# A recurrence written as a pipeline over tiles, a choice among 64 pairs, and a last stage with fewer dots and a second queue

### What is the reference?

```
def frame_step(state, inp):
    r_t, w_t, k_t, v_t, kk_t, a_t = inp
    sa = einsum('bhij,bhj->bhi', state, -kk_t)
    state = (state * w_t[:, :, None, :] + sa[..., None] * (kk_t * a_t)[:, :, None, :]
             + v_t[..., None] * k_t[:, :, None, :])
    return state, einsum('bhij,bhj->bhi', state, r_t)
```

```
s = einsum('thpd,hpkd->thpk', q, sub_keys)
top_s, top_i = top_k(s, 16)
cand_s = top_s[:, :, 0, :, None] + top_s[:, :, 1, None, :]
best_s, best_pos = top_k(cand_s.reshape(t, 8, 256), 16)
gate = softmax(best_s)
h = gelu(einsum('thkd,td->thk', u_table[idx], xb))
return einsum('thk,thkd->td', gate * h, v_table[idx])
```

### What was edited?

The recurrence is written out as five passes instead of a loop of four. A pass does the products and levels of tile `it` and, between them, the state steps and outputs of tile `it - 1`; the last pass has these alone. `KR`, the token-major copies, `A`'s query part and `U` have two buffers, the slices of B, C and V are read where they lie, and the two halves of W are added in one instruction. ACT, not DVE, copies the slices of `KR`. The product with the masked values moves to a pass's end.

The choice takes the top 16 of both sides in its first half, for all heads. The second half pairs them: of the 256 pairs of ranks (a, b) it keeps 64 in four strips, which hold every pair with (a + 1)(b + 1) at most 16, and finds a and b back by arithmetic on the position. Sixteen of the 80 dots of `peer_output` move into `peer_hidden`, four of them into the choices and twelve into the last rows; the 64 that are left are spread over 110 rows. In `peer_output` the loads of `hbuf` and `gbuf` go from SP's queue to ACT's.

```diff
@@ recurrence, the matrix engine: the stages became functions of a tile, called in this order @@
-            with pe.Fori(0, TT) as it:
...
+            for it in range(TT + 1):
+                new, old = it < TT, it >= 1
+                if new:
+                    turn(it)
+                if old:
+                    state_w(it - 1, 0)
+                for h in range(H2 if new else 0):
+                    products(it, h)
+                if old:
+                    state_sa(it - 1, 0)
+                for h in range(H2, HEADS if new else H2):
+                    products(it, h)
+                if old:
+                    state_ds(it - 1, 0)
+                if new:
+                    level_y(it, 0)
+                if old:
+                    state_w(it - 1, 1)
+                if new:
+                    level_tu(it, 0)
+                if old:
+                    state_sa(it - 1, 1)
+                if new:
+                    level_y(it, 1)
+                if old:
+                    state_ds(it - 1, 1)
+                if new:
+                    level_tu(it, 1)
+                if old:
+                    outputs(it - 1)
+                for l in range(2, LEVELS if new else 2):
+                    level_y(it, l)
+                    level_tu(it, l)
+                if new:
+                    masked_values(it)
@@ recurrence, ACT @@
+            keys_and_queries(0)
+            for it in range(TT + 1):
+                if it < TT:
+                    token_majors(it)
+                if it >= 1:
+                    solved(it - 1, 0)
+                    solved(it - 1, 1)
+                    outputs(it - 1)
+                if it + 1 < TT:
+                    keys_and_queries(it + 1)
+                if it < TT:
+                    masked_values(it)
@@ recurrence, DVE @@
-                for out, x in ((KR[:, :, 0, :], w.kk), (KR[:, :, 1, :], w.r), (B[:], w.b), (C[:], w.k), (Vs[:], w.v)):
-                    nc.vector.tensor_copy(out, x[:, :, toks]).then_inc(s_["slices"], 1)
...
+            for it in range(TT + 1):
+                new, old = it < TT, it >= 1
+                if old:
+                    state_w(it - 1, 0)
+                for h in range(HEADS if new else 0):
+                    read_products(it, h)
+                if old:
+                    state_next(it - 1, 0)
+                if new:
+                    first_inverses(it)
+                    read_y(it, 0)
+                if old:
+                    state_w(it - 1, 1)
+                if new:
+                    read_tu(it, 0)
+                    read_y(it, 1)
+                if old:
+                    state_next(it - 1, 1)
...
@@ -2323,8 +2453,11 @@
-CHOOSE_DOTS = {2: (4, 9), 3: (4, 9), 4: (1, 3, 5, 7, 9), 5: (1, 3, 5, 7, 9), 6: (1, 3, 5, 7, 9), 7: (1, 3, 5, 7, 9)}
-EARLY_DOTS = 48
+CHOOSE_DOTS = {2: (2, 5, 8), 3: (2, 5, 8), 4: (1, 3, 5, 7, 8, 9), 5: (1, 3, 5, 7, 8, 9), 6: (1, 3, 5, 7, 9),
+               7: (1, 3, 5, 7, 9)}
+EARLY_DOTS = 64
+PAIRS = 64
+STRIPS = ((0, 1, 16), (1, 3, 8), (4, 4, 4), (8, 8, 1))
@@ choose(n, half, r) @@
-                top = scores[:, tt, half * HEADS:(half + 1) * HEADS, :]
...
+                if half == 0:
+                    for side in range(2):
+                        some = [side * HEADS + a for a in range(HEADS)]
+                        top = scores[:, tt]
+                        every(HEADS, lambda a: nc.vector.max(val[:, some[a], 0:8], top[:, some[a], :]))
+                        step(5 * side)
...
+                    return
...
+                for a0, rows, width in STRIPS:
+                    ins = nc.vector.tensor_tensor(
+                        cand[:, :, at:at + rows * width].rearrange("p h (a b) -> p h a b", b=width),
...
+                link(nc.vector.tensor_scalar(a_, parts[:, 0], -1.0, 0.0, ALU.add, ALU.max))
+                link(nc.vector.scalar_tensor_tensor(out=a_, in0=parts[:, 1], scalar=-6.0, in1=a_, op0=ALU.add, op1=ALU.max))
...
                 for side, out in enumerate((i_, j_)):
...
+                    link(nc.vector.tensor_tensor(eq[:], ranks[:, side].unsqueeze(3).to_broadcast([P, HEADS, K, K]), iota16,
+                                                 ALU.is_equal))
+                    step(6 + 2 * side)
+                    link(nc.vector.tensor_tensor(eq[:], eq[:], sides[:, side].unsqueeze(2).to_broadcast([P, HEADS, K, K]),
+                                                 ALU.mult))
+                    step(7 + 2 * side)
+                    link(nc.vector.tensor_reduce(out[:, (n - 1) % 2], eq[:], AX.X, ALU.add))
@@ the twelve last rows of peer_hidden, DVE @@
                     row(r)
                     r += 1
+                    sparse.dot(dve, next(dots))
@@ dot_rows @@
-        if r % 6 != 5 and s < SLOTS_EACH:
+        if r * 7 // 12 != (r - 1) * 7 // 12 and s < SLOTS_EACH:
@@ peer_output, SP @@
             for r in range(KEYS):
-                if r + RING < KEYS:
-                    sp.wait_ge(gated, r + 1)
-                    sparse.load_row(sp, hbuf, gbuf, r + RING)
                 m.stream.load_after(sp, "v", r)
@@ peer_output, ACT @@
                 rounded(r + 1)
+                if r + RING < KEYS:
+                    sparse.load_row(act, hbuf, gbuf, r + RING)
                 m.stream.done(act, "v", r)
                 m.stream.high(act, "v", r)
```

More of the change, by code:

```diff
@@ L1964, in _, with outputs @@
+                    out = m.ps[rows, DS_AT, f * DH:(f + 1) * DH]
+                    cols = slice(h * DH, (h + 1) * DH)
+                    nc.tensor.matmul(out, Ct[chunk(c), it % 2, cols], Vt[chunk(c), it % 2, cols], start=True, stop=False)
+                    last = nc.tensor.matmul(out, Bt[chunk(c), it % 2, cols], SA[chunk(c), h, :], start=False, stop=True)
+                last.then_inc(ds_done, 1)
+            def outputs(it):
                 for h in range(HEADS):
                     rows, f = heads_of(h)
-                    out = m.ps[rows, 4, f * P:(f + 1) * P]
@@ L1972, in _ @@
-                    last = nc.tensor.matmul(out, Vt[:, h * DH:(h + 1) * DH], A[:, h, 3, :], start=False, stop=True)
-                last.then_inc(s_["yo_done"], 1)
+                        nc.tensor.matmul(m.ps[rows, YO_AT, f * P + DH * c:f * P + DH * c + DH], S[rows, (2 * it + c) % 3, f, :],
+                                         KR[rows, it % 2, f, 1, chunk(c)], start=False, stop=False, skip_group_check=True)
+                    last = nc.tensor.matmul(out, Vt[:, it % 2, h * DH:(h + 1) * DH], by_queries(it, h, 1),
+                                            start=False, stop=True)
@@ new lines, in solved, with outputs @@
+            def solved(it, c):
+                act.wait_ge(sa_done, it * 2 + c + 1)
+                if c == 0 and it >= 1:
+                    act.wait_ge(yo_done, it)
+                nc.scalar.mul(SA[chunk(c), :, :].rearrange("p h d -> p (h d)"), m.ps[chunk(c), SA_AT, :], -1.0
+                              ).then_inc(sa_read, 1)
+            def outputs(it):
+                act.wait_ge(yo_done, it + 1)
+                nc.scalar.copy(yr[:, :, tokens(it)], m.ps[:, YO_AT, :].rearrange("p (f t) -> p f t", f=F)
+                               ).then_inc(yo_read, 1)
@@ L1995, in _ @@
[L1995 to L2011 removed]
+            link = Chain(dve, chain_s)
@@ new lines, in _ @@
+            nc.vector.memset(S[:, 0], 0.0).then_inc(s_next, 1)
+            for it in range(TT + 1):
[16 more added lines that the diff above has]
+                    state_next(it - 1, 1)
+                for l in range(1, LEVELS if new else 1):
+                    if l >= 2:
+                        read_y(it, l)
+                    read_tu(it, l)
@@ new lines, in choose @@
+                step(3)
+                every(HEADS, lambda a: nc.vector.max_index(pos[:, a, 8:16], best[:, a, 8:16], crest[:, a, :]))
+                gates_out = sparse.gate[:].rearrange("p (h k) -> p h k", k=K) if n == 0 else g_[:, (n - 1) % 2]
+                nc.vector.tensor_tensor(gates_out, best[:], best[:, :, 0:1].to_broadcast([P, HEADS, K]), ALU.subtract
+                                        ).then_inc(diffed, 1)
+                for k, bits in enumerate((3, 2)):
+                    ins = nc.vector.tensor_scalar(part[:, k], pos[:], bits, None, ALU.logical_shift_right)
@@ new lines, in choose @@
+                nc.vector.tensor_copy(whole[:, 0], pos[:])
+                link(ins)
+                link(nc.vector.tensor_copy(parts[:], part[:]))
+                step(4)
+                p_, a_, b_ = whole[:, 0], ranks[:, 0], ranks[:, 1]
+                link(nc.vector.tensor_scalar(a_, parts[:, 0], -1.0, 0.0, ALU.add, ALU.max))
+                link(nc.vector.scalar_tensor_tensor(out=a_, in0=parts[:, 1], scalar=-6.0, in1=a_, op0=ALU.add, op1=ALU.max))
+                link(nc.vector.scalar_tensor_tensor(out=a_, in0=p_, scalar=-48.0, in1=a_, op0=ALU.add, op1=ALU.max))
@@ new lines, in choose @@
+                for k, (_, _, width) in enumerate(STRIPS):
```

(6 more changed lines are left out.)

409 lines of the change are left out of this document (212 added, 197 removed).

### Where does the old version spend its time?

One profiled execution on the slowest core, in us unless ns is written; L12 is line 12 of the kernel. 1 busy time (PEld: TensorE's weight loads), 2 busy tenths in 40 slices (PEclk: granted clock), 3 DMA queues, 4 the chain that ended last, 5 costly groups with the idle time before them and its releaser, 6 DMA issues. The chain is left out here.

```text
span 3279.5 us, 39268 instructions
## 1 busy us (share of the span) xinstructions
PE 2862.3 (87%) x14455; PEld 2325.5 (71%) x14455; DVE 2112.1 (64%) x3648; ACT 1240.4 (38%) x1690; POOL 410.4 (13%) x374
## 2 busy tenths in 40 slices
PE   7988879999939998588868799989998989989897
PEld 2875557777728765477746589989998976766686
DVE  2247338887842256644434418999988658888887
ACT  2248337777732255200012333333333333333332
POOL 0000010000010001000000000100010035555521
PEclk9999979999969999777768899999998999999999
DMA  7350459999922312100003325667776799999996
GB/s 260 97 205 10 146 224 369 375 380 364 367 99 77 90 39 74 49 1 0 0 0 116 92 82 163 209 193 226 236 236 184 218 350 384 397 376 397 381 352 240
DMA packets 374543, 660.68 MB, mean 201 GB/s; under 512 B 121184, under 2 KB 269920, under 8 KB 353504
## 3 DMA queue, kind: packets, MB, share of 16 engines
q1 hardware_dynamic: 230176, 466.48, 40.7%
q0 software_dynamic: 45792, 166.74, 13.7%
q10 hardware_dynamic: 98400, 25.17, 3.4%
HBM read 571.28 MB, written 87.03 MB: 201 GB/s over the span
## 5 line engine op out<-in xcount | busy, mean ns | idle before, releaser
L169 DVE TENSOR_TENSOR w_low<-raw,w_high 128x1024 fp32r<-128x1024 f32 x362 | 442.8, 1223 | 505.5 <-ACT w_high L160 503.1
L160 ACT CAST w_high<-raw 128x1024 fp32r<-128x1024 f32 x362 | 378.8, 1046 | 481.2 <-PE ps L324 469.4
L322 PE MATMUL ps<-x_high,w_high 128*128 128x384 f32 (+1 forms) x1456 | 524.9, 360 | 16.9 <-DVE x_low L2309 11.3
L324 PE MATMUL ps<-x_high,w_low 128*128 128x384 f32 (+1 forms) x1456 | 515.5, 354 | 0.0
L323 PE MATMUL ps<-x_low,w_high 128*128 128x384 f32 (+1 forms) x1456 | 515.3, 354 | 0.0
L266 DVE TENSOR_TENSOR wide_low<-wide_raw,wide_high 128x2048 fp32r<-128x2048 f32 x138 | 313.8, 2289 | 96.6 <-ACT wide_high L259 96.0
L2354 POOL DMA_INDIRECT sp_rows<-in_u_rows,sp_flat x128 | 186.7, 1458 | 1413.1 <-DVE sp_flat L2630 765.3
L322 PE MATMUL ps<-w_high,po_both_high 128*128 128x512 f32 x768 | 311.1, 405 | 52.5 <-DVE po_both_low L2815 52.5
L322 PEld LDWEIGHTS ps<-x_high,w_high 128*128 128x128 f32 x1456 | 275.3, 189 | 53.0 <-issue 35.9
L323 PE MATMUL ps<-w_low,po_both_high 128*128 128x512 f32 x768 | 305.1, 397 | 0.0
L324 PE MATMUL ps<-w_high,po_both_low 128*128 128x512 f32 x768 | 304.9, 397 | 0.0
(11 more groups left out here) (515 smaller groups left out, 5027.0 us busy)
## 6 DMA issues: line engine op xcount, KB each, us to landing
wide_raw<-in_w_experts SPq DMA_DIRECT2D x138, 1024.0 KB, 7.5
raw<-in_u SPq DMA_DIRECT2D x128, 512.0 KB, 3.9
raw<-in_v SPq DMA_DIRECT2D x128, 512.0 KB, 6.9
ada_raw<-in_ada_w SPq DMA_DIRECT2D x24, 1024.0 KB, 6.5
hbuf<-ph_h SPq DMA_DIRECT2D x128, 192.0 KB, 4.3
gbuf<-ph_staged ACTq DMA_DIRECT2D x6, 4096.0 KB, 34.4
xT<-hbuf SPq DMA_DIRECT2D x128, 192.0 KB, 7.7
xT<-gbuf SPq DMA_DIRECT2D x128, 192.0 KB, 8.2
```

The lines of the kernel that those rows point to most:

```text
L160: self.m.nc.scalar.copy(self.m.w_high[:, n % AHEAD, :], self.m.raw[:, n % RAW, :]).then_inc(self.m.high_done, 1)
L169: self.m.nc.vector.tensor_tensor(self.m.w_low[:, n % AHEAD, :], self.m.raw[:, n % RAW, :], self.m.w_high[:, n % AHEAD, :].bitcast(F32), AL ...
L322: nc.tensor.matmul(out, w[0], a[0], start=start, stop=False, **more)
L324: return nc.tensor.matmul(out, w[1], a[0], start=False, stop=stop, **more)
```

### How fast was the old version?

| | |
|---|---|
| three runs, us | 3281.95, 3290.4, 3298.74 (median 3290.4) |
| profiled execution, us | 3281.23; its span 3279.5 |
| busy in the span | PE 2862.3 us (87%), DVE 2112.1 (64%), ACT 1240.4 (38%), POOL 410.4 (13%) |
| recurrence | 1370.7 to 1684.9 us of the span |
| `peer_hidden` | 1968 to 2651 us |
| `peer_output` | 2651 to 3279.5 us |

### Faster or slower?

The edit saved 3.0% of the run time.

The changed kernel takes **3190.9 us** (median of 4 runs, 3184.1 to 3196.8) beside 3289.4 of the kernel before in the same session (4 runs, 3282.0 to 3298.7): a ratio of 0.970, 95% interval 0.966 to 0.973, some 98 us less. The prediction said 3203, in a range from 3168 to 3246.

What follows compares the result with a forecast made beforehand. No engine bounds the recurrence; PE and DVE load `peer_hidden`; DMA, then PE, bounds `peer_output`. Recurrence -55, choice -9, stores +7 and last stage -30 sum to -87: from 3290.4 to 3203 us, range 3168 to 3246.

Steps and rivals of the forecast that it cites:

- a term that was put at nothing: Output stage: moving the `hbuf` and `gbuf` loads to ACT's queue was counted as worth nothing.
- Recurrence, -55: Recurrence: interleaved passes, middle ones of 60.9 us, take 259.4 us in all against 314.2, so -55.
- level 0 with the second W 8.0: Recurrence, middle pass: level 0 together with the second W product takes 8.0 us.
- the clock rival: Recurrence: the inverses' wait drops the clock each pass, a pass nearer 70 us; total -59, 3231 us; chance 0.14.
- The choice, -9: `peer_hidden`: PE's stalls at first gate products shrink in even groups (-11.5), odd groups lose +1.8 and +0.6; together -9 us.
- The stores, +7: End of `peer_hidden`: gathers of the moved dots delay the last two gate stores, +7 us.
- +3 and +4: Last two gate stores: six gathers behind each cost 3 and 4 us.
- The last stage, -30: `peer_output`: 64 dots spread over 110 rows, 4.49 us a row, take 562 us against 592.1, so -30.
- I take -30, the rate as it stands, since the engines are full already: `peer_output`: transfer rate stays at 389 GB/s, so -30 us; a faster rate would give -41, a hurtful queue -15.
- Nearly a row: `peer_output`: ACT issues the `hbuf` and `gbuf` loads nearly a row earlier than SP would; gain called unknown.
- that case: `peer_output`: three queues take turns, gathers get a third of the rate and come late; kernel 3413 us; chance 0.04.
- better case: Whole kernel: recurrence -66, choice with stores -9 + 3, last stage -41; total -113, 3177 us; chance 0.15.

Runs made afterwards that it cites:

- e4: Changed kernel with the recurrence not interleaved, each pass doing its own tile from turning to outputs: recurrence 299.5 us, median 3233.4 us.
- e1: Changed kernel with the dots of before (48 early, none in the last rows, 80 late in five rows of six): median 3198.8 us.
- e2: Changed kernel with its 64 late dots packed into five rows of six instead of seven in twelve: sums 568.4 us, median 3198.1 us.
- e3: Changed kernel with the `hbuf` and `gbuf` loads back on SyncE, behind its wait for the product: sums 565.1 us, median 3203.5 us.
- e12: Changed kernel with the `hbuf` and `gbuf` loads on SyncE, issued one row earlier, ahead of the table's load: sums 554.0 us, median 3184.4 us.

### Why was the prediction right?

The sum was -87 and the medians show -98. Each term has the right sign. The three gains were larger than forecast and so was the loss at the stores, so the errors cancel in part; the largest, in the last stage, is a term that was put at nothing.

- **Recurrence, -55 against -58.9.** The structure held. In the second middle pass: the wait for the inverses (6.4 forecast, 5.8 from the last product on), level 1 with SA and step (7.9, 7.9), the outputs (6.4, 6.3), opening, first W and products (12.3, 12.6), levels 2 to 4 and masked values (19.9, 18.6). The step that failed is "level 0 with the second W 8.0": it took 10.8 there and 8.4 and 8.9 in the two other passes, since the clock falls in the wait ahead of it. That is the clock rival's mechanism, in this one place of a pass and for 0.4 to 2.8 us. The middle passes took 59.6, 62.0 and 60.2 against 60.9, the first 49.0 against 51, the last 24.4 against 25.7: the surplus of 4 is spread over the first, the middle ones (1 together) and the last. e4 shows that the interleaving did most of it.
- **The choice, -9 against -10.8 in groups 4 to 7.** Even groups were -6.6 and -5.0, together -11.6 beside the -11.5 forecast; the odd ones +0.8 and 0 instead of +1.8 and +0.6. Stalls are under 2 us in groups 4 and 6 as said, and 8.1 and 6.9 in 5 and 7, where over 7 was said: group 7 misses that by a little.
- **The stores, +7 against +10** (+9.6 at the end, and groups 8 and 9 together +0.4 instead of +3). The step that failed is "+3 and +4": the dots cost 6.7 at the last store and 1.4 in groups 8 and 9 (e1). Another 2.9 us at the end are there without those dots (e1: 22.9 against 20.0) and stay unexplained: some 2 of them are a store that lands later (32.3 us against 30.5), the rest lies between the landing and the first sum.
- **The last stage, -30 against -36.9.** Three experiments divide it: 9.6 for the sixteen dots fewer (e1, e2), 13.2 for spreading them (e2), and 14.1 for the loads' earlier issue (before against e1; 9.9 with 64 spread dots, e3). The step that failed is "I take -30, the rate as it stands, since the engines are full already". The engines were full at 389 GB/s and are full at 396: full did not mean that nothing waited. The prediction had seen that ScalarE issues earlier and priced that at nothing; 110 rows took 487.0 us instead of 494, and the rest 68.2 as forecast. "Nearly a row" was too much: 2.6 us of a row's 4.4, by the medians of e3 and the change. And with that term left out the stage gained less than the -30, not more: e3, which has the dots of the change and the loads where they were, shows -27.0. So what the forecast priced came out 3 us smaller, which is within the scatter of the sums, and the 10 us beside it were priced at nothing.
- **The rivals.** The gathers were not starved: they had 48% of the engines' time, just over the 47% from which that case would have begun, and the 15.5 us that the sums waited for them are far from its 180. The fear was a third of the time for each of three queues; the shares measured are 48, 30 and 25%, which fits the prediction's argument that the load queues leave turns free. The Trainium skill ("DMA: Bandwidth & Descriptors", "Queues, rings and completion order") has each engine go round the queues that it has work for, a packet at a time; no run here has three full queues, so none tests it. The "better case" (-113) was missed by 7 us in the recurrence, 5 in the choice with its stores and 4 in the last stage.
- **Untouched code** moved by +12 in the profiled pair (+14.7 and -2.6), which would have hidden an eighth of the gain had one profile been read alone.

### What carries over to other kernels?

A prefetch has two properties, the queue and the moment of its issue, and only the second was worth time here: look at what stands ahead of a DMA in its issuer's program, for a full DMA share says nothing of whether one load in the mix comes too late. Spread optional traffic rather than packing it: rows without it run at the compute's pace and can't catch up on what the packed ones lost (13 us here, from two spacings). Where an in-order TensorE waits for another engine, move even a small product into the wait: it was free in all three passes here, and in one of them the clock also came back sooner behind it.

### What did the runs show of the hardware?

- Behind the same wait of 4.6 to 4.7 us, in three passes of the same code, the levels that followed had a clock of 0.77 over 8.4 us, 0.58 over 10.9 us and 0.72 over 8.9 us. With waits of 2.2 to 2.8 us there, and a small product ahead of them, the level had 0.74 to 0.79 over 7.0 to 7.4 us.
- 16 DMA engines that read as full could still move more: the same 110 rows of the last stage ran at a share of 1.01 and 385 GB/s in e3, at 1.03 and 392 in the change, at 1.03 and 394 in e12.
- The 4 MB store of gates landed anywhere between 24.2 and 39.3 us in one execution; without the twelve gathers of 512 KB about the last two stores the last one landed 7 us sooner, and with four or three more hidden rows beside it up to 43 us after its issue.
- The first stretch, the same code in all fourteen kernels, took 1370.7 to 1385.8 us, where the recurrence behind it repeated within 0.5 us in nine kernels and the 555 us of sums within 3.5 in six.
